# Output projection one sample step later, x added by VectorE, merge rows asked for by SyncE

**Trace summary.** One profiled execution on the slowest core, in us unless ns is written; L12 is line 12 of the kernel. 1 busy time (PEld: TensorE's weight loads), 2 busy tenths in 40 slices (PEclk: granted clock), 3 DMA queues, 4 the chain that ended last, 5 costly groups with the idle time before them and its releaser, 6 DMA issues.

```text
span 908.0 us, 12199 instructions
## 1 busy us (share of the span) xinstructions
PE 760.9 (84%) x5016; PEld 364.6 (40%) x5016; DVE 356.2 (39%) x822; ACT 178.2 (20%) x390; POOL 119.5 (13%) x167
## 2 busy tenths in 40 slices
PE   4699999999998097979798025499999999999994
PEld 3244443444445053535454012354444444444431
DVE  3203164258877196665722164610031101100146
ACT  4001000244453121313232000101101101111132
POOL 1310010200002112221211010010000000000044
PEclk9699999999999599999999557599999999999997
DMA  8987394820008939898987710559889999999882
GB/s 321 373 294 292 117 364 125 325 73 12 1 13 331 372 130 391 350 391 341 389 356 272 266 67 28 220 187 357 337 319 410 401 396 427 402 400 401 357 288 106
DMA packets 37434, 249.78 MB, mean 275 GB/s; under 512 B 4841, under 2 KB 6249, under 8 KB 23938
## 3 DMA queue, kind: packets, MB, share of 16 engines
q1 hardware_dynamic: 23490, 156.35, 43.9%
q0 software_dynamic: 9952, 83.57, 24.4%
q10 hardware_dynamic: 3936, 9.07, 3.1%
HBM read 232.45 MB, written 16.53 MB: 274 GB/s over the span
## 4 chain that ended last, share of the span: by engine, by line
PE 66%; DMA 18%; DVE 9%; issue 2%; POOL 2%; ACT 1%; SPq 1%; ACTq 0%; POOLq 0%; DVEq 0%
PE ps L779 9%; PE ps L2349 7%; DMA sb<-in_cache_v,ints 7%; PE ps L2359 7%; PE ps L2384 7%; PE ps L1073 5%; PE ps L2356 5%; PE ps L1597 4%; PE ps L1564 3%; DMA sb<-in_w_ada 3%; DMA sb<-in_w_out 3%; DMA sb<-in_x_sample 2%; PE ps L1516 2%; PE ps L2389 2%; PE ps L536 2%
## 5 line engine op out<-in xcount | busy, mean ns | idle before, releaser
L2359 PE MATMUL ps<-sb 128*128 128x512 f32 (+1 forms) x256 | 112.9, 594 | 0.0
L779 PE MATMUL ps<-sb 128*128 128x512 f32 x192 | 87.2, 609 | 1.4 <-DVE sb L437 1.4
L818 DVE STREAM_TRANSPOSE sb<-sb 128x1024 f32<-128x1024 f32 (+1 forms) x72 | 76.5, 1100 | 0.0
L1597 PE MATMUL ps<-sb 128*128 128x512 f32 x128 | 58.4, 611 | 18.9 <-DMA sb<-in_w_out 18.9
L2283 DVE TENSOR_TENSOR sb<-sb,ps 128x512 f32<-128x512 f32 (+1 forms) x16 | 10.9, 684 | 160.3 <-PE ps L2359 87.1
L2349 PE MATMUL ps<-sb 128*128 128x512 f32 x144 | 66.1, 613 | 1.0 <-ACT sb L2201 0.9
L2384 PE MATMUL ps<-sb 128*128 128x512 f32 x144 | 63.5, 594 | 0.0
L1073 PE MATMUL ps<-sb 128*128 128x512 f32 x128 | 59.2, 597 | 0.3 <-DVE sb L976 0.3
L2359 PEld LDWEIGHTS ps<-sb 128*128 128x128 f32 (+1 forms) x256 | 42.0, 167 | 34.0 <-issue 34.0
L779 PEld LDWEIGHTS ps<-sb 128*128 128x128 f32 x192 | 36.5, 195 | 45.8 <-issue 44.5
L2356 PE MATMUL ps<-sb 128*64 128x512 f32 x112 | 49.6, 595 | 0.0
(11 more groups left out here) (347 smaller groups left out, 985.2 us busy)
## 6 DMA issues: line engine op xcount, KB each, us to landing
sb<-in_w_gate SPq DMA_DIRECT2D x16, 2048.0 KB, 18.7
sb<-in_w_up SPq DMA_DIRECT2D x16, 2048.0 KB, 9.8
sb<-in_w_down SPq DMA_DIRECT2D x16, 2048.0 KB, 14.1
sb<-in_w_ada SPq DMA_DIRECT2D x12, 2048.0 KB, 18.1
sb<-in_w_in SPq DMA_DIRECT2D x5, 2048.0 KB, 24.2
y_rows<-sb SPq DMA_DIRECT2D x9, 512.0 KB, 15.5
sb<-in_w_out SPq DMA_DIRECT2D x2, 2048.0 KB, 24.4
sb<-in_x_prompt SPq DMA_DIRECT2D x4, 512.0 KB, 4.9
```

The source lines that it names most:

```text
L779: last = pe.matmul(PS[:, n % 4, :], L.hT[:, k, t * P:t * P + P], w[:, k, :], start=k == 0, stop=k == KC - 1)
L818: dve.transpose(block, block).then_inc(self.turned, 1)
L1597: last = pe.matmul(PS[:, 5, :], mixT(t)[:, k, :], wo[c][:, k, :], start=k == 0, stop=k == KC - 1)
L2359: last = pe.matmul(PS[0:n, 1, :], x[:, k, :], w_up[:, k, :], start=k == 0, stop=k == KC - 1)
```

**Timings so far.**

| what | value |
|---|---|
| median of 3 runs | 909.11 us |
| the profiled execution's own time | 909.85 us |
| its span in the trace | 908.0 us |
| TensorE busy | 760.9 us (84%) |
| VectorE busy | 356.2 us (39%) |
| ScalarE busy | 178.2 us (20%) |
| GpSimd busy | 119.5 us (13%) |
| HBM traffic, mean | 274 GB/s |
| sample attention: first scores to last values | 288.26 to 494.15 us |
| merge: last values to the first gather of h2 rows | 494.15 to 578.64 us |

**Task.**

```python
a = rms_norm(attend(q, k, v, lam), g_subln) * (1.0 - lam_init)    # differential attention, 8 heads
u = gelu(zu); vs = layer_norm(gelu(zs), sgu_ln_g, sgu_ln_b)
s_out = spatial_gating(u, vs, sgu_ws, sgu_bs, chunk_len)
mix = concatenate([a.reshape(B, S, ATT_W), s_out], -1) @ w_out    # the output projection
x = x + ga1 * rms_norm(mix, g_post_mix)                           # called x1 in the kernel
h2 = rms_norm(x, g_pre_ffn) * (1 + sc2) + sh2
f = hier_moe(h2, ...)     # router logits h2 @ (w_rg, w_re), top 1 of 4 groups, top 2 of 4 experts
x = x + ga2 * rms_norm(f, g_post_ffn)
```

**Modification.** Each half of the projection moves one step later and to between the scores and the values of its step. Its raw sum leaves the accumulator at once through ScalarE (take_half), for both halves. x is loaded into SBUF by SyncE and added by VectorE, where a DMA from GpSimd's queue accumulated it. The product of gain and gate rows (gates) moves from step 0 to step 1. The last half is projected after the last values. SyncE asks for the merge rows at the last scores and stores h2; GpSimd fetches the sample output. In the merge the head norm comes before any h2 tile, and the last prompt tile is turned after the sample tile's projection.

```diff
...
+            for t in range(3):
+                if t:
+                    sp.wait_ge(log_done, t)
+                else:
+                    sp.wait_ge(gated, 1)
+                sp.dma_start(x_of[t], a["x_prompt"][0, t * P:(t + 1) * P, :]).then_inc(x_in, 16)
...
+            def fetch(b):
+
+                pool.dma_start(self.o_rows[ST * b:ST * b + ST].rearrange("t (h d) -> t h d", h=H),
+                               self.o_sample[b].rearrange("(h t) d -> t h d", h=H)).then_inc(self.o_in, 16)
+
+            def root1(t):
 
                 pool.wait_ge(sq1, 2 * t + 2)
                 first = ss1a[:, t:t + 1]
                 link(pool.tensor_scalar(first, first, 1.0, D * EPS, ALU.mult, ALU.add))
                 link(pool.tensor_scalar(ss1[:, t:t + 1], ss1[:, t:t + 1], first, 1.0 / D, ALU.add, ALU.mult))
                 pool.tensor_tensor(ss1[:, t:t + 1], ss1[:, t:t + 1], L.cst("half")[:, 0:1], ALU.pow).then_inc(rs1, 1)
-                pool.wait_ge(scaled, 2 * t + 2)
-                pool.dma_start(x1_of(t), a["x_prompt"][0, t * P:(t + 1) * P, :], accum_op=ALU.add).then_inc(x1_in, 16)
-
+
+            def root2(t):
+
+                pool.wait_ge(sq2, t + 1)
+                self.power(pool, link, ss2[:, t:t + 1], 1, P, 1.0 / D, rs2)
+
+            self.roots = root1, root2
...
+                if b % 2 and b >= 3:
+                    root1((b - 3) // 2)
+                if b % 2 == 0 and b >= 4:
+                    root2((b - 4) // 2)
...
-                if b % 2 and b >= 3:
-                    t = (b - 3) // 2
-                    pool.wait_ge(sq2, t + 1)
-                    self.power(pool, link, ss2[:, t:t + 1], 1, P, 1.0 / D, rs2)
+                if b == SB:
+                    pool.wait_ge(s_done, SB)
+                    for i in range(2):
+                        pool.wait_ge(o_out[i], 16 * (4 - i))
+                    for i in range(SB - 1):
+                        fetch(i)
                 pool.wait_ge(o_ready, b)
                 pool.dma_start(self.o_sample[b - 1:b].rearrange("a r d -> r (a d)"), om[(b - 1) % 2]
                                ).then_inc(o_out[(b - 1) % 2], 16)
+            pool.wait_ge(o_out[1], 16 * 4)
+            fetch(SB - 1)
...
+            def take_half(u):
+
+                t, c = u // 2, u % 2
+                act.wait_ge(half_done, u + 1)
+                if c == 0 and t:
+                    act.wait_ge(x1_made, t)
+                dst, accum = (raw0, ss1a) if c == 0 else (L.mix[:, t, 512:], ss1)
+                square(dst, PS[:, 5, :], accum[:, t:t + 1], sq1)
+                act.wait_ge(sq1, u + 1)
+                act.activation(dst, PS[:, 5, :], ACT.Copy).then_inc(half_free, 1)
+
+            def square_x1(t):
+                act.wait_ge(x1_made, t + 1)
+                square(x1T, x1_of(t), ss2[:, t:t + 1], sq2)
...
-                f, par, t = b - 1, b % 2, b // 2 - 1
-                if b % 2:
-                    act.wait_ge(half_done, b)
-                    square(raw0, PS[:, 5, :], ss1a[:, t + 1:t + 2], sq1)
-                    act.wait_ge(sq1, b)
-                    act.activation(raw0, PS[:, 5, :], ACT.Copy).then_inc(half_free, 1)
-                elif b:
-                    act.wait_ge(half_done, b)
-                    square(L.mix[:, t, 512:], PS[:, 5, :], ss1[:, t:t + 1], sq1)
+                f, par = b - 1, b % 2
+                if b >= 2:
+                    take_half(b - 2)
...
-                    if b and b % 2 == 0:
-                        act.wait_ge(x1_in, 16 * t + 16)
-                        if t:
-                            act.wait_ge(log_done, t)
-                        square(x1T, x1_of(t), ss2[:, t:t + 1], sq2)
...
-                if b % 2 and b <= 5:
-                    evac_mix((b + 1) // 2)
-                if b % 2 == 0 and 2 <= b < SB:
-                    act.wait_ge(sq2, t + 1)
-                    evac_x1(t)
-                    keep_logits(t)
-            self.late_tile = square, evac_x1, keep_logits
+                if b % 2 == 0 and 2 <= b <= 6:
+                    evac_mix(b // 2)
+                if b % 2 and b >= 3:
+                    square_x1((b - 3) // 2)
+                    evac_x1((b - 3) // 2)
+                if b % 2 == 0 and b >= 4:
+                    keep_logits((b - 4) // 2)
...
-                for f, src in enumerate((raw0, PS[:, 5, :])):
-                    dve.scalar_tensor_tensor(L.mix[:, t, 512 * f:512 * f + 512], src, ss1[:, t:t + 1], gate[f],
-                                             ALU.mult, ALU.mult).then_inc(scaled, 1)
+                dve.wait_ge(half_free, 2 * t + 2)
+                for f, src in enumerate((raw0, L.mix[:, t, 512:])):
+                    last = dve.scalar_tensor_tensor(L.mix[:, t, 512 * f:512 * f + 512], src, ss1[:, t:t + 1], gate[f],
+                                                    ALU.mult, ALU.mult)
+                link(last)
+                if t < 3:
+                    dve.wait_ge(x_in, 16 * t + 16)
+                else:
+                    dve.wait_ge(x3_in, 16)
+                dve.tensor_tensor(x1_of(t), x1_of(t), x_of[t], ALU.add).then_inc(x1_made, 1)
+
+            def gates():
+
+                dve.wait_ge(rows_in, 96)
+                for f in range(2):
+                    last = dve.tensor_tensor(gate[f], gate[f], x1T[:, 512 * f:512 * f + 512], ALU.mult)
+                last.then_inc(gated, 1)
...
-                if b and b % 2 == 0:
-                    residual(b // 2 - 1)
...
-                    dve.wait_ge(rows_in, 96)
-                    for f in range(2):
-                        last = dve.tensor_tensor(gate[f], gate[f], x1T[:, 512 * f:512 * f + 512], ALU.mult)
-                    link(last)
                     dve.wait_ge(self.setup, HP + 1)
+                if b % 2 and b >= 3:
+                    residual((b - 3) // 2)
...
-                if b == 1:
-                    scaled_weights()
                 if 1 <= b < SB:
                     summed(f, 1 - par)
-            self.last_sum = summed
+                if b == 1:
+                    gates()
+                if b == 2:
+                    scaled_weights()
...
-                    pe.wait_ge(mix_ev, 2 * (1 + b // 2))
-                if b % 2 and b >= 3:
-                    pe.wait_ge(x1_ev, b - 1)
-                    pe.wait_ge(log_kept, (b - 1) // 2)
+                    pe.wait_ge(mix_ev, 2 * ((b - 1) // 2 + 1))
+                if b >= 4:
+                    pe.wait_ge(x1_ev, 2 * ((b - 2) // 2))
+                if b >= 5:
+                    pe.wait_ge(log_kept, (b - 3) // 2)
...
-                if c:
-                    pe.wait_ge(half_free, t + 1)
-                elif t:
-                    pe.wait_ge(scaled, u)
+                if u:
+                    pe.wait_ge(half_free, u)
...
+            def x1_turn(t):
+
+                pe.wait_ge(x1_made, t + 1)
+                pe.wait_ge(s_read, 5 * min(2 * t + 3, SB - 1) + 5)
+                if t == NT - 2:
+                    pe.wait_ge(at_act, 3 * SB)
+                    pe.wait_ge(half_free, SB)
...
-            project_half(0)
             for b in range(1, SB + 1):
                 f, par = b - 1, b % 2
                 for part in range(3):
                     weights(f, part, 1 - par)
                 if b < SB:
                     scores(b, par)
+                    project_half(b - 1)
                 values(f)
-                if b < SB:
-                    if b % 2 and b <= 5:
-                        mix_turn((b + 1) // 2, b)
-                    if b % 2 == 0:
-                        x1_turn(b // 2 - 1, b)
-                    project_half(b)
-                    if b % 2 == 0:
-                        logits(b // 2 - 1)
+                if b % 2 == 0 and b <= 6:
+                    mix_turn(b // 2, b)
+                if b == SB:
+                    logits(2)
+                    project_half(b - 1)
+                if b % 2 and b >= 3:
+                    x1_turn((b - 3) // 2)
+                if b % 2 == 0 and 4 <= b < SB:
+                    logits((b - 4) // 2)
...
+            def store(t):
+                sp.wait_ge(h2_done, (1, 2, 4, 5, 5)[t])
+                sp.dma_start(self.h2[P * t:P * t + rows(t), :], hv[t][0:rows(t)]).then_inc(h2_out2[t % 2], 16)
+
+            sp.wait_ge(self.sample["scores"], SB)
+            for dst, c in zip(mod_s, (2, 4, 3)):
+                sp.dma_start(dst, self.mod[0:NS, c * D:(c + 1) * D]).then_inc(rows_in, 16)
+            for dst, n in ((g_post, "g_post_mix"), (g_pre, "g_pre_ffn")):
+                sp.dma_start(dst, a[n].partition_broadcast(P)).then_inc(rows_in, 16)
+            for dst, c in ((scale2, 4), (shift2, 3)):
+                sp.dma_start(dst, self.mod[NS, c * D:(c + 1) * D].partition_broadcast(P)).then_inc(rows_in, 16)
+            sp.dma_start(x_s, a["x_sample"].rearrange("b t n -> (b t) n")).then_inc(rows_in, 16)
+            sp.wait_ge(self.sample["s_read"], 5 * SB)
```

(137 more changed lines are left out.)

2 lines of the change are left out of this document (removed).

**Forecast.** Bounds: TensorE's transfer waits in the sample loop, then TensorE nearly idle from 494 to 578 us behind VectorE's waits for merge rows and sample output. Terms 6.5 + 12 + 7 + 23 + 4 - 2, about 50 us, gave 859 us, range 845 to 876.

**Effect.** Run time went down by 4.3%.

The changed kernel takes 869.85 us (median of 4 runs, 867.91 to 870.08) beside 908.3 us before: the ratio is 0.9568, 95% interval 0.9529 to 0.9608. The profiled execution took 870.07 us, its span is 868.2 us. The forecast was 859 us, 845 to 876.

The account below looks back on a forecast made before the run.

Parts of the forecast that it names:

- the 6.5 us: Start of sample loop: weights and scores of sample 1 run while w_out is on its way, saving 6.5 us.
- The projection between scores and values: Sample loop: key pages mostly land before value pages are asked for; about 12 of 15.5 us of waits go.
- The rival: Sample loop, posed with a follow-up run: value-page waits went because gathers start 16 us earlier; no chance given.
- The last projection (7 us): End of sample loop: the last projection (7.13 us) leaves the path to the last values, counted as 7 us.
- Last values to head norm: Before the merge: 37 us shrink to about 14 for last sum, store and fetch behind seven fetches; 23 saved.
- The merge rows: Merge: VectorE stands 27.72 us until these rows land; asking at the last scores is part of 23 us saved.
- Smaller terms: ScalarE freed of evacuations behind h2 stores: 4 us; against it two h2 tiles before routing, longer GpSimd queue: 2 us.
- The strongest rival to a faster kernel: Sample loop: held-back key turns and gathers cost 3 us per sample, expert weights late; 920 us; slower by over 1%: 0.03.

**Why the prediction was right, and which of its terms were not.**

The change was forecast to save about 50 us (859 us, range 845 to 876); it saved 38.5 us (869.85 us). Direction and range held, two terms of the sum did not.

**Main cause.** Most of the gain, 24.2 of the 39.8 us between the two spans, lies in the sample loop before the values of the last sample but one end, and what costs most when it alone is put back is that VectorE no longer stands for the gate rows before it turns the keys of sample 1. The turns start at 301.34 us instead of 317.88, the scores of sample 1 end at 317.0 instead of 333.4, and the first projection follows just as w_out has come. With the gate product alone put back ahead of the turns, the kernel took 884.32 us, 15.1 us (by ratio) of the 38.5 lost again, and nothing behind made up for it. The forecast had this as 6.5 us, the weights and scores taken out from behind w_out. Against the kernel before, the values of sample 0 start 9.1 us earlier, counted from the first scores: the 6.5 us, 2.0 us of a first projection that takes 7.11 us instead of 9.11, and 0.6 us ahead of it. The run shows more than that because, with the projection now behind the scores, the old wait holds scores and projection both: there the values of sample 0 start 6.8 us later than before the change. So the 15.1 us are what the move is worth with the new order, and not its share of a sum.

**The projection between scores and values.** Forecast: 12 of the 15.5 us of waits on value pages go, because the key pages have mostly landed before the value pages are asked for. Measured: 15.0 go, and with the projections alone put behind the values 9.2 us of waits came back. The reason given holds only in part. In the changed kernel the keys asked for at 317.27 and 318.63 took 11.1 and 15.4 us to land, so they landed between 328 and 334 us, while value pages were asked for at 327.23 and 329.48. What the traces show is that the requests lie apart and that value pages land sooner: those asked for between 319 and 392 us took 17.0 to 21.5 us before the change, 12.5 to 16.9 after it, and 15.5 to 23.3 with the projections put back. The rival, that the waits went since the gathers start 16 us earlier, falls: with the gathers' start late and the projections in their new place no matmul waited for value pages, and with both put back there were 7.0 us (one run). Why 7.0 and not the 15.5 us of before is open; x was still added by VectorE there and not by an accumulating DMA, which was not tried alone.

**The last projection (7 us).** This term failed. Behind the last values instead of ahead of them, it did bring these nearer to the values before them (9.3 us instead of 14.1), but put back alone it left the distance from the values before them to the head norm at 33.2 us (33.3 with the change), and cost 1.4 us by the ratio, within the noise.

**Last values to head norm.** Forecast: 37 us shrink to 14, 23 saved. Measured: 24.0 us are left, 13.1 saved. The step that failed is that the last sum, the store of the last sample's output and its fetch, behind seven other fetches, would take about 14 us. It gave the store no duration of its own, and 14 us leave room only for one near the 3.44 us of the trace before, where the DMA engines moved 63 GB/s. Moved earlier it runs beside 8 MB of expert weights, and took 13.4 us to land with the DMA engines busy throughout (DMA share 0.99 to 1.05, 370 GB/s). With the weights held until the store had landed, it took 3.96 us at 75 GB/s, the head norm came 14.7 us behind the last values, and the kernel took 861.19 us, 8.6 us less than the change. The 14.7 us are near the forecast in the sum and not in the parts: the fetch took 6.42 us there and 5.92 in the changed kernel, against 1.66 before. The trace before also held the other price: the same store, of the samples ahead of the last two, took 12.1 to 16.4 us there, all six times.

The Trainium skill, page "DMA: Bandwidth & Descriptors", section "Queues, rings and completion order", says that each of the engines takes turns between the queue rows it has packets for, and that a semaphore increment lands only after every earlier write of that engine, across its queues. The first half, taken alone, would let the packets of a 16 KB store through between those of the weights; the second would hold its completion behind writes already under way. The trace of the changed kernel fits the second: the expert weights w_up, asked for at 457.10, 13 us ahead of the store, landed after 27.3 us, at 484.4, and the store at 483.7. But it is no proof. With the merge rows asked for late w_up had landed at 471.3 and the store only at 485.9, and in the kernel before the store of the last sample but one, asked for at 483.34, 2.8 us behind w_up, landed after 5.6 us, 4.9 us ahead of it. That the completion and not the bytes was late is not shown by any run here.

**What is left of the sum.** Put back one at a time, the gate product costs 15.1 us, the place of the projections 4.6, the early rows 5.6 and the last projection 1.4, together 26.7 of 38.5 us. These prices do not simply add: the first two cost 17 us together (one run), not 19.7. So the other 12 us are not the price of what is left, and only some of them can be said to lie with parts that were not tried alone: the last sum ahead of the wait for the rows, the adding by VectorE, the stores of h2 off ScalarE, the order in the merge. Counted by stretches of the two traces, whose spans differ by 39.8 us, the first step of the loop gave 9.1 us (6.5 forecast), the rest of the loop to the end of the values of the last sample but one 15.1 (12), the last sample's stretch 4.8 (7), the way to the head norm 13.1 (23) and the merge behind it 5.1 (2); 7.5 us not forecast went the other way, 0.8 ahead of the loop, 4.0 at the first gather of h2 rows and 2.7 in experts and combine.

**What swallowed gains.** The same store stands behind both terms that came out small. The head norm starts when the sample output is back, and in the changed kernel and the five variants of it that asked for expert weights at the end of the values of the last sample but one, the store landed 24.7 to 28.8 us behind the first of these requests, though it was itself asked for 12.4 to 17.6 us behind it. So what TensorE gains behind that point mostly makes the store wait longer: with the projections behind the values the last values ended 10.9 us later and the head norm 3.3 us.

**The merge rows.** Asked for late again, they landed at 495.67 and the kernel was 5.6 us slower by ratio, with intervals that overlap (9.2 us at the head norm in the trace). They were the longest wait of the merge before (27.72 us), as the forecast had it, but they were not all of it: with them early, the store ends last.

**Smaller terms.** Stores of h2 off ScalarE, less two h2 tiles before the routing: forecast 2 us, measured 5.1 between head norm and first gather. Not forecast: the first gather of h2 rows takes 9.6 us to TensorE's first work instead of 5.6, and experts with combine 2.7 us more. In both traces two weight loads of 2 MB are asked for just ahead of that gather, 8.2 us before it earlier and 4.4 us now; that these hold it is argued, not shown. The strongest rival to a faster kernel, that VectorE's larger share would hold back key turns and the last gathers (920 us), did not come: behind the first step no matmul waits for key turns, and 0.5 us in all for value pages.

The two rows behind the gather, from the chain of waits, of the kernel before and of the changed one:

```profile
578.64 5.57 DMA sb<-h_rows,ints
```

```profile
532.23 9.51 DMA sb<-h_rows,ints
```

**What to carry to other kernels.**

When a wait for some rows sits in the in-order queue of an engine that feeds the critical one, put the use of the rows behind the feeding work; here that was worth 15 us with the new order of the projection, and cost nothing that the traces show. Before a small store and fetch are counted at the duration that a trace shows, ask what will be on the DMA engines at the time they are moved to: with large prefetches asked for 4 to 14 us ahead it took 13.4 us and not 3.4, and holding them until the small transfer had landed won 8.6 us. The same transfer at other places of the same trace is the first thing to look at: in the busy loop it took 12 to 16 us already. Work taken off one side of a join gains only until the other side, here a transfer with its own start, ends last.

**What the runs showed of the hardware.**

A 16 KB store from GpSimd's queue landed in 3.44 us and 3.96 us with the DMA engines at 63 and 75 GB/s, and in 13.4 us with them at 370 GB/s, mostly on weights from SyncE's queue: a queue of its own did not shield it. Load alone does not set the time: beside such weights it took 7.7 to 16.4 us in the changed kernel and five variants of it, and 5.6 us in the kernel before, 3.2 us behind the first of them.

TensorE's granted clock, a mean over a stretch of its two levels (0.5 is 1.2 GHz, 1.0 is 2.4 GHz), was 0.92 in the kernel before from 318 to 344 us, right behind an 18.9 us pause, and 1.00 in the changed kernel over the same stretch; the first projection took 9.11 us before and 7.11 us after. The lower level did not go away. It fell on the weights of sample 1, behind a pause of 9.75 us: 0.50 from 308.6 to 312.3 us, and 3.68 us for them instead of 2.09. But there the first half of w_out was still on its way (it landed at 317.8), so the 1.6 us were hidden, and the path behind w_out was 2 us shorter, which the forecast had not counted.
